# The norms' factors move from GpSimd's products into the weights' copies

**Profiler page.** The page is one execution under the profiler, slowest core; times in us unless marked ns, Lnnn a source line. Parts: engine busy times, 40 slices in busy tenths (PEclk is TensorE's granted clock), DMA queues, the critical chain, the costliest instruction groups (busy, mean ns, idle before and its releaser), DMA issues.

```text
span 650.8 us, 12087 instructions
## 1 busy us (share of the span) xinstructions
PE 623.5 (96%) x4714; PEld 600.6 (92%) x4714; DVE 401.2 (62%) x612; ACT 298.4 (46%) x580; POOL 123.8 (19%) x140
## 2 busy tenths in 40 slices
PE   8899999999999899997999999999999989899996
PEld 7899999999999799997999999988999978789996
DVE  5375677545564782268557767467788775764414
ACT  6786533422432352256223422365566667763311
POOL 0120100100120243145315400210000126640002
PEclk9999999999999899999999999999999989999999
DMA  8922380370261363232243420331101126776004
GB/s 300 342 78 75 104 250 18 99 214 22 65 202 59 118 210 103 66 117 95 66 114 84 130 65 2 112 86 30 34 23 44 50 67 206 229 232 253 2 1 162
DMA packets 66280, 73.68 MB, mean 113 GB/s; under 512 B 8112, under 2 KB 58544, under 8 KB 66096
## 3 DMA queue, kind: packets, MB, share of 16 engines
q1 hardware_dynamic: 66224, 72.91, 35.5%
HBM read 62.12 MB, written 10.78 MB: 112 GB/s over the span
## 4 chain that ended last, share of the span: by engine, by line
PE 62%; DVE 16%; ACT 10%; DMA 4%; issue 4%; POOL 3%; SPq 1%; DVEq 0%; ACTq 0%; POOLq 0%
PE bank L1500 20%; PE bank L1502 19%; PE bank L1501 19%; DVE slab_lo L1193 2%; ACT prob L1127 2%; DMA x_nat<-in_x_sample_dram 2%; DVE pT_lo L1193 2%; DMA stage<-in_cache_ckv_dram 2%; ACT slab_hi L936 1%; DVE rows L1189 1%; DVE rows L1416 1%; DMA stage<-in_v0g_dram 1%; DVE prob L1468 1%; DVE qN_lo L1193 1%; POOL skL L916 1%
## 5 line engine op out<-in xcount | busy, mean ns | idle before, releaser
L1500 PE MATMUL bank<-slab_hi,hat_hi 128*128 128x256 f32 (+2 forms) x600 | 172.1, 287 | 5.0 <-DVE hat_lo L1193 3.4
L1502 PE MATMUL bank<-slab_hi,hat_lo 128*128 128x256 f32 (+2 forms) x600 | 171.0, 285 | 0.0
L1501 PE MATMUL bank<-slab_lo,hat_hi 128*128 128x256 f32 (+2 forms) x600 | 170.9, 285 | 0.0
L1500 PEld LDWEIGHTS bank<-slab_hi,hat_hi 128*128 128x128 f32 x600 | 116.4, 194 | 6.3 <-DVE hat_lo L1193 4.2
L1501 PEld LDWEIGHTS bank<-slab_lo,hat_hi 128*128 128x128 f32 x600 | 116.4, 194 | 0.0
L1502 PEld LDWEIGHTS bank<-slab_hi,hat_lo 128*128 128x128 f32 x600 | 116.3, 194 | 0.0
L1193 DVE TENSOR_TENSOR slab_lo<-stage,slab_hi 128x1024 fp32r<-128x1024 f32 (+3 forms) x70 | 84.4, 1206 | 14.1 <-ACT slab_hi L936 12.6
L1500 PE MATMUL bank<-hat_hi,slab_hi 128*128 128x320 f32 x256 | 79.8, 312 | 0.5 <-DVE rows L1424 0.4
L1502 PE MATMUL bank<-hat_hi,slab_lo 128*128 128x320 f32 x256 | 79.1, 309 | 0.0
L1501 PE MATMUL bank<-hat_lo,slab_hi 128*128 128x320 f32 x256 | 79.1, 309 | 0.0
L936 ACT ACTIVATE slab_hi<-stage 128x1024 fp32r<-128x1024 f32 (+3 forms) x70 | 70.9, 1013 | 14.9 <-POOL stage L869 6.0
(11 more groups left out here) (339 smaller groups left out, 1441.2 us busy)
## 6 DMA issues: line engine op xcount, KB each, us to landing
stage<-in_a_w_in_dram SPq DMA_DIRECT2D x22, 512.0 KB, 5.0
stage<-in_b_w_in_dram SPq DMA_DIRECT2D x10, 512.0 KB, 4.0
st_s<-in_state_gla_dram SPq DMA_DIRECT2D x4, 1024.0 KB, 6.3
out_dram<-st_s SPq DMA_DIRECT2D x4, 1024.0 KB, 5.5
stage<-in_a_w_out_dram SPq DMA_DIRECT2D x8, 512.0 KB, 4.6
stage<-in_ckvT_dram SPq DMA_DIRECT2D x8, 512.0 KB, 3.7
stage<-in_cache_ckv_dram SPq DMA_DIRECT2D x8, 512.0 KB, 4.2
stage<-in_b_w_out_dram SPq DMA_DIRECT2D x8, 512.0 KB, 4.2
```

What stands on the lines that cost most here:

```text
L1500: pe.matmul(out, a[0], b[0], start=first, stop=False)
L1501: pe.matmul(out, a[0], b[1], start=False, stop=False)
L1502: return pe.matmul(out, a[1], b[0], start=False, stop=last)
```

**Starting point.**

- median of 3 runs: 648.56 us (647.64 to 653.98)
- the profiled execution: 652.62 us, span 650.8 us
- TensorE matmul busy: 623.5 us (96%), 4714 instructions
- VectorE busy: 401.2 us (62%), 612 instructions
- ScalarE busy: 298.4 us (46%), 580 instructions
- GpSimd busy: 123.8 us (19%), 140 instructions
- mean granted clock: 0.988

**Computes.**

```python
def rmsnorm(x, g):
    y = x * rsqrt(mean(x * x, axis=-1, keepdims=True) + EPS)
    return y * g
...
h = rmsnorm(x, norm_pre);  proj = h @ w_in                      # a_w_in, b_w_in
o = rmsnorm(o, head_norm); o = o * silu(gate); y = o @ w_out    # layer A: a_w_out
lat = rmsnorm(x, kv_norm) @ kv_w_down
q = rmsnorm(q_lat, q_norm) @ w_uq                               # b_w_uq
```

**Change tried.** The staged piece is no longer multiplied in place. ScalarE's copy to `slab_hi` takes the factor as its scale, and VectorE's `slab_lo` becomes one `scalar_tensor_tensor`, (stage times factor) minus `slab_hi`. A factor is one number for each partition and row, so a window with factors is done row by row: a piece of four rows of 256 columns has four instructions on each of the two engines. Windows without factors are done whole. GpSimd has no part in pieces, and ScalarE waits for the piece's DMA and the factors' DMA instead.

```diff
--- before.py
+++ after.py
@@ -272,7 +272,7 @@
 
 
 PARTS = {
-    "const": ("sp", "pool"), "piece": ("sp", "pool", "act", "dve"), "lds": ("sp",), "sts": ("sp",), "stp": ("sp",), "ldr": ("sp",),
+    "const": ("sp", "pool"), "piece": ("sp", "act", "dve"), "lds": ("sp",), "sts": ("sp",), "stp": ("sp",), "ldr": ("sp",),
     "och": ("sp",), "y0": ("pe", "act", "dve"), "oy": ("sp",), "keep": ("sp",), "ldk": ("sp",), "yt": ("pe", "act", "dve"), "sum": ("pool",), "xk": ("act", "dve"), "xn": ("act",), "vx": ("pe",), "rq": ("pool",), "rr": ("pool",), "plo": ("dve",), "gw": ("act", "dve"),
     "gf": ("dve",), "gfh": ("act",), "vo": ("act",), "gfl": ("dve",), "vg": ("act", "dve"), "glT": ("pe", "act"), "g0": ("pe", "act", "dve"), "em": ("act",), "xT": ("pe", "act", "dve"),
     "z": ("pe", "dve", "act"), "ln": ("act",), "lg": ("dve",), "lgh": ("act", "dve"), "qp": ("pe",), "rs": ("act",), "c": ("pe", "act"), "e": ("act",),
@@ -298,8 +298,6 @@
         return ("pe", "act")
     if step == APART:
         return ("sp", "act")
-    if step[0] == "piece" and not any(w[5] for w in SLABS[step[1]][step[2]]):
-        return ("sp", "act", "dve")
     return PARTS[step[0]]
 
 
@@ -695,16 +693,29 @@
 
             return vN[:, (h + 4) % HB, :, :, :]
 
-        def spot(n, i):
+        def spot(n, i, whole=None):
 
             _kind, name, j = STAGED[n]
+            whole = stage[n % NSTAGE] if whole is None else whole
             _w, k0, k1, _c0, cols, _g = SLABS[name][j][i]
             if name == "kq":
                 wide = sum(w[4] for w in SLABS[name][j])
                 at = sum(w[4] for w in SLABS[name][j][:i])
-                return stage[n % NSTAGE][:, 0:(k1 - k0) * wide].rearrange("p (k n) -> p k n", n=wide)[:, :, at:at + cols]
+                return whole[:, 0:(k1 - k0) * wide].rearrange("p (k n) -> p k n", n=wide)[:, :, at:at + cols]
             at = sum((w[2] - w[1]) * w[4] for w in SLABS[name][j][:i])
-            return stage[n % NSTAGE][:, at:at + (k1 - k0) * cols].rearrange("p (k n) -> p k n", n=cols)
+            return whole[:, at:at + (k1 - k0) * cols].rearrange("p (k n) -> p k n", n=cols)
+
+        def gained(n):
+
+            _kind, name, j = STAGED[n]
+            to = [x[:, j * PITCH[name]:(j + 1) * PITCH[name]] for x in weights(name)]
+            for i, (_w, k0, k1, _c0, _cols, g) in enumerate(SLABS[name][j]):
+                whole = [spot(n, i, x) for x in (*to, None)]
+                if g:
+                    for k in range(k1 - k0):
+                        yield [x[:, k, :] for x in whole], gain[g][:, k0 + k:k0 + k + 1]
+                else:
+                    yield whole, None
 
         def staged_as(kind, step):
 
@@ -712,9 +723,6 @@
             if kind == "cr":
                 return x[:, 0:PAST]
             return x[:, :].rearrange("p (k n) -> p k n", n=PAST if kind == "ct" else KL)
-
-        def used(name, j):
-            return sum((w[2] - w[1]) * w[4] for w in SLABS[name][j])
 
         block = ctx.enter_context(nc.Block())
 
@@ -859,15 +867,7 @@
                 if "pool" not in parts(step):
                     continue
                 kind = step[0]
-                if kind == "piece":
-                    _, name, j = step
-                    n = STAGED_NO[step]
-                    pool.wait_ge(stage_in[n % NSTAGE], STAGE_COUNT[n])
-                    pool.wait_ge(gains_in, 16 * (len(gain) - 1))
-                    for i, (w, k0, k1, c0, cols, g) in enumerate(SLABS[name][j]):
-                        if g:
-                            last = pool.tensor_tensor(spot(n, i), spot(n, i), over(gain[g][:, k0:k1], cols), MUL)
-                elif kind == "rq":
+                if kind == "rq":
                     pool.wait_ge(done["act"], AT["act"][("xn", NT - 1)])
                     r = S1(("r",), stat2)
                     link(pool.tensor_scalar(r, S1(("x",)), 1.0 / D, EPS, MUL, ADD))
@@ -957,8 +957,10 @@
                         after(act, "pe", "ss", SB - 1)
                     for b in BEFORE[name]:
                         after(act, "pe", *USERS[b])
-                    m = used(name, j)
-                    last = copy(weights(name)[0][:, j * PITCH[name]:j * PITCH[name] + m], stage[n % NSTAGE][:, 0:m])
+                    if any(w[5] for w in SLABS[name][j]):
+                        act.wait_ge(gains_in, 16 * (len(gain) - 1))
+                    for (hi, _lo, x), g in gained(n):
+                        last = copy(hi, x) if g is None else act.activation(hi, x, ACT.Copy, scale=g)
                 elif kind == "xk":
                     k = step[1]
                     act.wait_ge(x_in[k], 16)
@@ -1222,10 +1224,8 @@
                 if kind in ("piece", "plo"):
                     _, name, j = step
                     after(dve, "act", "piece", name, j)
-                    m = used(name, j)
-                    hi, lo = weights(name)
-                    c = slice(j * PITCH[name], j * PITCH[name] + m)
-                    last = low(lo[:, c], stage[STAGED_NO["piece", name, j] % NSTAGE][:, 0:m], hi[:, c])
+                    for (hi, lo, x), g in gained(STAGED_NO["piece", name, j]):
+                        last = low(lo, x, hi) if g is None else dve.scalar_tensor_tensor(lo, x, g, raw(hi), MUL, SUB)
                 elif kind == "xk":
                     k = step[1]
                     last = dve.scalar_tensor_tensor(hat[1][:, k, :], x_raw[:, k, :], gain["a_norm_pre"][:, k:k + 1], raw(hat[0][:, k, :]), MUL, SUB)
```

**After the run.** New time over old: 1.0161, so slower.

The changed kernel is slower: 660.62 us (660.18 to 662.6, 6 runs) against 650.87 us (647.64 to 654.36, 6 runs), a ratio of 1.0161 with a 95% interval of 1.0128 to 1.0193. Its profiled execution took 660.19 us, with a span of 658.4 us and a mean granted clock of 0.988, which is also that of the profiled execution of before.

What follows compares the result with a forecast made beforehand. The prediction took TensorE to bound the kernel, busy 623.5 of 650.8 us. Path terms of +2.4, about +2 and +3 us, less some 3 us coming back, were summed to +4 us, 648.6 to about 652.5 us, range 646 to 660.

Steps and rivals of the forecast that it cites:

- The direction and the mechanism: Between 180 and 450 us, a longer copy shows only where a wait is already short of slack; sum +4 us.
- That TensorE bounds the kernel: Whole kernel: TensorE is busy 623.5 of 650.8 us, with only some 9 us of waits between 180 and 450 us.
- The length of a piece: Four rows of 256: ScalarE 2.05 us for 1.06, VectorE 1.91 for 1.25; in all about 35 and 24 us added.
- The wait for line 1309: At the first output piece pair: copies and subtractions ahead of the 3.0 us wait go from 3.6 to about 6.0, +2.4 us.
- The wait for the rotary queries: The same pair of pieces before the rotary queries lengthens the path by about +2 us.
- The heads' pieces: The eight pieces of the heads: about 1.1 us more each on ScalarE, +3 us on the path.
- What came back: Without GpSimd's products (52 us), perhaps 14 us of VectorE's time returns; on the path some 3 us, with hat_lo waits.
- the list of places: The path sum's places: the line 1309 wait (+2.4), before the rotary queries (about +2) and the heads' pieces (+3).
- The case for 646 us: If the products' slowing of VectorE costs more path than traced waits show: 5 us back against 3 lost, 646 us.
- The rival named in the forecast: VectorE freed from the products' slowing outweighs the losses, 646 us; chance of faster by over 1% put at 0.06.
- A second one: Rival from the experiments: stages come free later and GpSimd's absence shifts waits; heads' pieces alone under 1.5 us slower; no chance given.

**Why the prediction was wrong.**

The forecast was 4 us more than the 648.6 of the first three runs of the kernel before, 652.5 us in a range of 646 to 660. Measured were 660.6 against 650.9 in six runs of each, 9.8 us more. The direction and the mechanism (longer copies that show where a wait is short of slack) were right, the size was less than half.

The main cause of the slowdown is that one copy and one subtraction for each piece of weights became three to eight, most of them with a factor to read, on two engines that stand one behind the other ahead of TensorE, at places where TensorE had no slack left. With the factors left out and the pieces done whole the kernel took 648.35 us, so the rows with their factors cost 12.3 us. TensorE's idle time at eleven matmuls between 180 and 520 us rose from 8.4 to 17.4 us (6.7 without the factors). The eight pieces of the attention heads alone, done this way, made the kernel before 6.4 us slower, and the other pieces alone 5.5 us.

- That TensorE bounds the kernel: right. Its busy time did not change (623.5 and 622.6 us), and the profiled executions, both with a mean clock of 0.988, differ by 7.6 us of gaps between matmuls.
- The length of a piece: a row of 256 was put at 0.51 us on ScalarE and 0.48 on VectorE, from means of single instructions. Consecutive rows overlap, and took 0.43 and 0.42 us: a piece of four 1.7 us on each, not 2.05 and 1.91. ScalarE's busy time rose by 22 us instead of 35 (the forecast's own terms give 33, for 30 pieces where 32 were changed), and VectorE's on the pieces by 13 (84.4 to 97.7) instead of 24. This error made the forecast too dark, not too bright.
- The wait for line 1309 (the gated rows of layer A, behind the first two output pieces), forecast +2.4 us: measured +1.6. The forecast calls its 3.6 us both copies and both subtractions; they are one copy and both subtractions (1.06 and twice 1.25), which is the right chain, as the second copy runs beside the first subtraction. The wait for the rotary queries, forecast +2: +1.6. The heads' pieces, forecast +3: +4.7 (1.1 us at each of three heads, 0.9 at a fourth, 0.5 ahead of them, where TensorE waits for the low part of a head's queries). Together 7.4 us were forecast here and 7.9 measured: the heads were put too low, and the other two too high.
- What came back, forecast 3 us of the waits for `hat_lo` (the low part of the normalized activations) and of slow VectorE work: VectorE did get its 14 us, as estimated, but most of them lay off the path. Of the two waits for `hat_lo` one fell, from 1.9 to 0.3 us; the other had nothing to do with GpSimd (1.5 us also without the products) and grew. With GpSimd's products gone and nothing put in their place the kernel gained 2.6 us.
- The step that failed is the list of places: the prediction said that a longer copy shows only where little slack is left, and then summed it over the two waits that it had read ahead of a piece and the heads. Between 290 and 365 us, where the copies for layer B are interleaved with its activations, three further waits grew by 1.0, 1.1 and 0.8 us; the second had been 0.00 in the kernel before. None of this 2.9 us was in the sum. The first two are the rows' (0.0 of growth in the kernel without factors); of the third's 0.8 us, 0.4 came there too, with GpSimd's products gone.
- The clock was not in the sum at all. The mean granted clock of the runs fell from 0.9905 to 0.9867, up to 2.6 us.
- The case for 646 us lets 5 us come back against 3 us lost, while the sum itself loses 7.4 us: with these it would have been about 651. Measured were 7.9 us lost at the same places and 1.6 back.

With the measured terms the sum is 1.6 + 1.6 + 4.7 + 2.9 - 1.6 (the one wait that fell), some 9 us, and with the clock up to 12; measured were 9.8.

The rival named in the forecast, that freeing VectorE of GpSimd would outweigh the rows, fell: freeing it is worth 2.6 us and the rows cost 12.3. A second one, that the staging ring or the order of waits without GpSimd spreads the loss, fell with the heads' pieces, whose wait of 4.6 us went and came with them, and with the kernel without factors, which lacks GpSimd's products and was not slower. Splitting by engine gave 0.65 us at a head for ScalarE's rows alone, 0.46 for VectorE's alone and 1.10 for both. What stays open: these two kernels took 9.1 and 8.8 us more than the one without factors, together 17.9 where both engines by rows make 12.3. Their idle time comes nearer to adding up (7.0 and 4.9 us, 11.9 together, against 10.7 with both); they had a lower clock each, and what made it lower is not settled.

**What to carry to other kernels.**

Work on an idle engine that is done ahead of time costs little, even at 1.9 us a piece; moved into the copies of two engines that follow each other it is paid twice, and in full, wherever TensorE is already fed just in time. Before such a move, look for the places where the consumer's wait is zero, not only for those where it waits: compare when the piece's last instruction ends with when TensorE gets there. And where an instruction signals only at the end of a group, cutting the group into more instructions delays the next engine by all of the added length.

**What the runs showed of the hardware.**

Short instructions in a row overlap: scaled rows of 256 have a mean of 498 ns on ScalarE, but 32 of them keep it busy for 0.43 us each; VectorE's have 480 ns, and 0.42 us.

A GpSimd product slows VectorE's work on SBUF that runs beside it: the 128x384 product of line 1416 took 0.41 us alone and 1.6 to 2.1 us beside one. The 14 us of VectorE's time that came back without the products went with 2.6 us (0.4 to 3.5) of the kernel's.

The clock also moved with the gaps. Windows of 215 to 225 us, before and then changed (us, then busy time of each engine, granted clock, DMA share, GB/s):

```profile
215.00:225.00 10.00, 7.01 (x53) 6.61 (x46) 8.52 (x15) 4.05 (x13) 1.41 (x6) 0.83 0.38 105
```

```profile
215.00:225.00 10.00, 5.71 (x33) 5.75 (x34) 9.24 (x21) 4.03 (x15) 1.18 (x4) 0.66 0.35 105
```

At the matmul that the kernel before began at 218.6 us it had waited for 3.0 us, the changed one for 4.6. The clock was at half (1.2 of 2.4 GHz) for 3.4 us there in the one and for 6.8 in the other. But with the heads' pieces alone changed it was 6.8 us after the same 3.0 us of waiting, and with the heads put back 3.4 after 4.6, so the length of the wait doesn't decide it alone. That the kernels with more waiting had the lower mean clock is what the runs show, with one exception: row by row without factors, 3.3 us more waiting at the 0.9905 of before. The rule behind it is open.
